# A two-layer kernel: the compressed attention branch made a side job, the first norm scaled by a diagonal on TensorE

## The diff under test

- First norm: VectorE scales the identity by each row's factor (128 x 128), and TensorE multiplies x with that diagonal, so turning and scaling are one matmul; the gain is multiplied on the way out of the bank. The vs values are projected tile by tile between the turns, x and the weights arrive in smaller pieces.
- The two hidden layers of the compressed branch go to the two halves of one bank's partitions, taken in turn; the position rows, windows and bias are done earlier. Blocks are padded from 31 to 32 for each group.
- The rest of the compressed branch is the first side job of attention, ahead of the recurrence's projection, two row tiles at once (128 x 512); attention waits for what it reads, not for the end of the stage.
- The transfers of the recurrence rows are issued with the first small ones, and ScalarE takes two heads' logarithms together, then their exponentials.

```diff
-NB = NG * NC
+NB = 32
...
+def first_norm_vector(dve, K, N):
+    for t in range(TT):
+        norm_stats(dve, K, N, t)
+        dve.wait_ge(K.at(N.name, "scale", t), K.at("ident"))
+        dve.tensor_scalar(N.diag[t][:, :], K.c("ident"), N.st[:, 4 * t + 3:4 * t + 4], ALU.mult).then_inc(*K.done(N.S.dve, N.name, "row", t))
+        if t:
+            first_norm_out(dve, K, N, t - 1)
+    first_norm_out(dve, K, N, TT - 1)
...
+        f = slice(half * 4, half * 4 + 4)
+        dve.wait_ge(K.at(N.name, "turned", t, half))
+        dve.tensor_tensor(N.out[:, f, t * P:(t + 1) * P], norm_bank(K, N, t, half), spread(N.gainT[:, f], P), ALU.mult).then_inc(
+            *K.done(N.S.dve, N.name, "out", t, half, frees=[(N.name, t, half)]))
...
+            i = pe.matmul(b[:, j * P:(j + 1) * P], K.x[:, t, f * P:(f + 1) * P], N.diag[t][:, :])
...
-            pe.wait_ge(before, B.ready())
+            pe.wait_ge(before, B.ready(h))
...
-        B.ready = lambda: K.end(M.S)
+        B.ready = lambda h: [K.at("nsa", "normed", 2 + h % NR), K.at("nsa", "vs", "out"), K.at("nsa", "vw", "out")]
...
+ROW_ORDER = 3, 0, 2, 1
...
+def compressed_tensor(pe, K):
+    M, C, done, at, ring = K.nsa, K.nsa.C, K.done, K.at, "one side bank"
+    for _ in range(4):
+        yield
+    for half in range(2):
+        b, before = K.take(ring, "compressed", "score", half)
+        pe.wait_ge(before, at("compressed", "key", 1))
+        for j in range(2):
+            i = ROW_ORDER[2 * half + j]
+            for r in range(NR):
+                m = pe.matmul(b[:, (j * NR + r) * DH:(j * NR + r + 1) * DH], M.qT[:, r, i * P:(i + 1) * P], C.key[:, :])
+        m.then_inc(*done(C.S.pe, "compressed", "score", half))
+        yield
+        yield
+    for half in range(2):
+        b, before = K.take(ring, "compressed", "turn", half)
+        pe.wait_ge(before, at("compressed", "prob", half))
+        for q in range(4):
+            m = pe.transpose(b[:, q * P:(q + 1) * P], C.p[half][:, q * P:(q + 1) * P], K.c("ident"))
+        m.then_inc(*done(C.S.pe, "compressed", "turned", half))
+        yield
+        yield
+    for n, i in enumerate(ROW_ORDER):
+        b, before = K.take(ring, "compressed", "value", i)
+        pe.wait_ge(before, at("compressed", "copied", n // 2), at("compressed", "v", 3))
+        for q in range(2):
+            lo = (n % 2 * 2 + q) * P
+            m = pe.matmul(b[:, q * 256:(q + 1) * 256], C.pT[n // 2][:, lo:lo + P], C.v[:, :])
+        m.then_inc(*done(C.S.pe, "compressed", "value", i))
...
+def compressed_scalar(act, K):
+    M, C, done, at = K.nsa, K.nsa.C, K.done, K.at
+    head_log_scalar(act, K, M, 5)
+    head_log_scalar(act, K, C, 0, DH)
+    head_exp_scalar(act, K, M, 5)
+    head_exp_scalar(act, K, C, 0, DH)
+    for _ in range(4):
+        yield
+    for half in range(2):
+        act.wait_ge(at("compressed", "less", half))
+        act.activation(C.p[half], C.p[half], ACT.Exp).then_inc(*done(C.S.act, "compressed", "prob", half))
...
+    dve.wait_ge(at("compressed", "bias set"), at("nsa", "bias skewed"), at("nsa", "gate", "out"))
+    for n, i in enumerate(ROW_ORDER):
+        col = P * i + P - CB
+        m = min(NC, col // CS + 1)
+        (pstep, p_), (hstep, h_), _ = M.big[:, :, :].ap
+        first = M.big[:, :, col:col + 1]
+        src = bass.AP(tensor=first.tensor, offset=first.offset, ap=[[pstep, p_], [hstep, NR], [NR * hstep, NG], [-CS, m]])
+        dve.tensor_copy(C.bias[:, n, :].rearrange("p (r g n) -> p r g n", r=NR, g=NG)[:, :, :, 0:m], src).then_inc(
+            *done(C.S.dve, "compressed", "bias", n))
+        dve.tensor_scalar(C.gate[:, n, :].rearrange("p (r g) -> p r g", r=NR),
+                          M.gate[:, i, 0:3 * NH:3].rearrange("p (g r) -> p r g", g=NG), K.c("valid_c")[:, i:i + 1], ALU.mult).then_inc(
+            *done(C.S.dve, "compressed", "gate", n))
+    yield
+    yield
+    head_norm_vector(dve, K, M, 5, M.qT[:, 3, :], M.gains[:, 0:1])
...
+        s, mx = C.p[half], C.st[:, half, 0, :]
+        dve.wait_ge(at("compressed", "score", half), at("compressed", "bias", 2 * half + 1))
+        dve.tensor_tensor(s, K.place.get(("compressed", "score", half), K.banks[0])[:, :],
+                          C.bias[:, 2 * half:2 * half + 2, :].rearrange("p j c -> p (j c)"), ALU.add).then_inc(
+            *done(C.S.dve, "compressed", "biased", half, frees=[("compressed", "score", half)]))
+        dve.wait_ge(at("compressed", "biased", half))
+        dve.tensor_reduce(mx, heads(s), ALU.max).then_inc(*done(C.S.dve, "compressed", "max", half))
+        dve.wait_ge(at("compressed", "max", half))
+        dve.tensor_tensor(heads(s), heads(s), spread(mx, NB), ALU.subtract).then_inc(*done(C.S.dve, "compressed", "less", half))
...
 def nsa_tensor(pe, K):
...
+    first_norm_turn(pe, K, K.n1, 0)
+    b, before = K.take("banks", "nsa", "vs")
+    for t in range(TT):
+        if t + 1 < TT:
+            first_norm_turn(pe, K, K.n1, t + 1)
+        pe.wait_ge(before, at("weights", "nsa vs"), at("n1", "out", t, 1))
+        i = values(b, v, 3 * P, t)
+    i.then_inc(*done(S_.pe, "nsa", "vs"))
...
-    i.then_inc(*done(S_.pe, "nsa", "pe"))
     b, before = K.take("banks", "nsa", "hidden")
-    pe.wait_ge(before)
-    for j in range(2):
-        v1 = K.place["weights", "nsa w1", j][:, :].rearrange("p (m n) -> p m n", m=16)
-        wj = M.win[:, j, :, :, :].rearrange("p g n m -> p (g n) m")
-        pe.wait_ge(at("weights", "nsa w1", j), at("nsa", "window", j, 1))
-        sums(pe, b[0:NB, j * 256:(j + 1) * 256], lambda k: wj[:, :, k], lambda k: v1[:, k, :], CB // 2).then_inc(
-            *done(S_.pe, "nsa", "hidden", j, frees=[("weights", "nsa w1", j)]))
+    v1 = [K.place["weights", "nsa w1", j][:, :].rearrange("p (m n) -> p m n", m=16) for j in range(2)]
+    wj = [M.win[:, j, :, :, :].rearrange("p g n m -> p (g n) m") for j in range(2)]
+    pe.wait_ge(before, at("nsa", "window pad"), [at("weights", "nsa w1", j) for j in range(2)], at("nsa", "window", 1, NG - 1))
+    for k in range(CB // 2):
+        for j in range(2):
+            i = pe.matmul(b[j * DH:(j + 1) * DH, 0:CHID], wj[j][:, :, k], v1[j][:, k, :], start=(k == 0), stop=(k == CB // 2 - 1))
+    i.then_inc(*done(S_.pe, "nsa", "hidden", frees=[("weights", "nsa w1", j) for j in range(2)]))
 
...
+        if r == NR - 2:
+            b, before = K.take("banks", "nsa", "act")
+            pe.wait_ge(before, at("nsa", "hid"))
+            for u in range(2):
+                i = pe.transpose(b[:, u * P:(u + 1) * P], M.hid[:, 3, u * P:(u + 1) * P], K.c("ident"))
+            i.then_inc(*done(S_.pe, "nsa", "act"))
...
+    rwkv_vectors_tensor(pe, K)
+    head_sum_tensor(pe, K, M, 5, S, "inner value banks")
+    head_sum_tensor(pe, K, M.C, 0, DH, "one side bank")
+
     side = Side()
-    side.jobs.append(rwkv_project_tensor(pe, K, range(11)))
+    side.jobs += [compressed_tensor(pe, K), rwkv_project_tensor(pe, K, range(11))]
     attention_tensor(pe, K, M.A, side)
...
+    rwkv_rows_scalar(act, K)
...
+    head_log_scalar(act, K, M, 0)
+    head_log_scalar(act, K, M, 1)
+    head_exp_scalar(act, K, M, 0)
+    head_exp_scalar(act, K, M, 1)
...
+    load(("weights", "nsa kw"), lambda t: [(weight_view(t, 280), w_in[:, :, COL_KW:COL_KW + 280])])
+    load_first_layer(0)
...
+    load_first_layer(1)
...
+    x_rows(0)
+    sp.dma_start(K.consts[:, 0:P], K.consts_dram[:, 0:P]).then_inc(*K.landed(K.ident_in, "ident"))
+    x_rows(1)
+    sp.dma_start(v[:, :, 3 * P:4 * P], w_in[:, :, COL_VS:COL_VS + P]).then_inc(*K.landed(K.vs_in, "weights", "nsa vs"))
+    x_rows(2)
+    x_rows(3)
+    sp.dma_start(v[:, :, 0:3 * P], w_in[:, :, COL_KC:COL_KC + 3 * P]).then_inc(*K.landed(K.w_in[t0.name], "weights", "nsa kc"))
```

More of the change, by code:

```diff
@@ L455, in norm_turn, with first_norm_scalar, first_norm_out, first_norm_turn @@
             i = pe.transpose(b[:, j * P:(j + 1) * P], N.rows[t][:, f * P:(f + 1) * P], K.c("ident"))
+        i.then_inc(*K.done(N.S.pe, N.name, "turned", t, half))
+def first_norm_scalar(act, K, N):
+    act.preload_act_table_set("sqrt_and_others")
+    act.dma_start(N.gainT[:, :], K.w[N.gain_name].rearrange("o (k p) -> p (o k)", p=P), slow=True).then_inc(
+        *K.landed(K.gain_in, N.name, "gain"))
+    for t in range(TT):
+        norm_square(act, K, N, t)
+def first_norm_vector(dve, K, N):
+    for t in range(TT):
+        norm_stats(dve, K, N, t)
+        dve.wait_ge(K.at(N.name, "scale", t), K.at("ident"))
[3 more added lines that the diff above has]
+    first_norm_out(dve, K, N, TT - 1)
+def first_norm_out(dve, K, N, t):
+    dve.wait_ge(K.at(N.name, "gain"))
+    for half in range(2):
[3 more added lines that the diff above has]
+            *K.done(N.S.dve, N.name, "out", t, half, frees=[(N.name, t, half)]))
+def first_norm_turn(pe, K, N, t):
+    for half in range(2):
+        b, before = K.take("banks", N.name, t, half)
+        pe.wait_ge(K.at(N.name, "row", t), before)
+        for j in range(4):
+            f = half * 4 + j
```

(172 more changed lines are left out.)

173 lines of the change are left out of this document (65 added, 108 removed).

## What the kernel has to compute

```python
h = rmsnorm(x, attn_norm_g)
q, k_c, v_c, k_s, v_s, k_w, v_w, nsa_gate, rwkv_in, gate_a, gate_b = split(h @ w_in)
# compressed branch: 31 blocks of 32 tokens, stride 16, each flattened (2048) -> 256 -> 64
kc = rmsnorm(gelu(blocks(k_c) @ cmp_w1_k) @ cmp_w2_k, k_norm_g)
vc = gelu(blocks(v_c) @ cmp_w1_v) @ cmp_w2_v
p_c = masked_softmax(einsum('bgrsd,bgcd->bgrsc', q, kc) + bias_c, dist_c >= 0)
o_cmp = einsum('bgrsc,bcgd->bsgrd', p_c, vc)
# o_slc, o_win: causal attention with a distance bias over k_s, v_s and k_w, v_w
o_a = sigmoid(gate)[0] * o_cmp + sigmoid(gate)[1] * o_slc + sigmoid(gate)[2] * o_win
o_b = rwkv7_mixer(rwkv_in, ...)          # a recurrence on its own projected columns
x = x + merge(o_a, o_b) @ w_out ; x = x + conv_ffn(rmsnorm(x), ...)
# then a second layer: sparse attention, gated linear attention, 32 experts
```

## Baseline

| | |
|---|---|
| time, median of 3 runs | 1820.63 us (1819.99 to 1821.52) |
| the profiled execution, its span | 1825.01 us, 1823.2 us |
| TensorE matmuls, weight loads busy | 1678.9 us (92%), 1077.5 us (59%) |
| VectorE, ScalarE busy | 754.8 us (41%), 545.6 us (30%) |
| chain that ended last | TensorE 87%, VectorE 5%, ScalarE 4%, DMA 2% |
| first norm, projections, hidden layer and queries | 0 to about 127 us |
| the compressed branch's chain | about 127 to 161 us |
| attention with the side job, then the turn of its output | 161.60 to 338.41 us |

### One profiled run, no edit

One profiled execution on the slowest core, in us unless ns is written; L12 is line 12 of the kernel. 1 busy time (PEld: TensorE's weight loads), 2 busy tenths in 40 slices (PEclk: granted clock), 3 DMA queues, 4 the chain that ended last, 5 costly groups with the idle time before them and its releaser, 6 DMA issues.

```text
span 1823.2 us, 25069 instructions
## 1 busy us (share of the span) xinstructions
PE 1678.9 (92%) x10409; PEld 1077.5 (59%) x10411; DVE 754.8 (41%) x1510; ACT 545.6 (30%) x960; POOL 80.7 (4%) x97
## 2 busy tenths in 40 slices
PE   6987999878999998999999999899999949999994
PEld 3645555558966677888888887343744834333331
DVE  2115334565362235554553551393434551222223
ACT  1242233632241133443442431541433301111110
POOL 0000000000000000010110100000000011000001
PEclk9996999988999999999999999899999969999997
DMA  5730130010030432324213142101030457999984
GB/s 164 199 96 13 35 127 1 1 47 3 4 124 26 175 118 82 115 70 139 92 48 125 35 140 98 46 2 46 1 139 0 154 195 278 386 399 396 378 338 167
DMA packets 124857, 228.13 MB, mean 125 GB/s; under 512 B 25196, under 2 KB 75894, under 8 KB 120648
## 3 DMA queue, kind: packets, MB, share of 16 engines
q1 hardware_dynamic: 113596, 202.19, 31.5%
q0 software_dynamic: 5728, 12.63, 2.0%
q10 hardware_dynamic: 5420, 11.71, 1.7%
HBM read 267.36 MB, written 21.01 MB: 158 GB/s over the span
## 4 chain that ended last, share of the span: by engine, by line
PE 87%; DVE 5%; ACT 4%; DMA 2%; issue 1%; POOL 0%; ACTq 0%; POOLq 0%; SPq 0%; DVEq 0%
PE bank L379 19%; PE bank L386 10%; PE bank L384 10%; PE bank L385 10%; PE bank L3150 9%; PE bank L1180 6%; PE bank L3173 5%; PE bank L598 3%; PE bank L1359 2%; PE bank L575 2%; PE bank L2633 1%; PE bank L3131 1%; PE bank L588 1%; PE bank L1404 1%; PE bank L1302 1%
## 5 line engine op out<-in xcount | busy, mean ns | idle before, releaser
L379 PE MATMUL bank<-hT,w 128*128 128x512 f32 (+4 forms) x640 | 205.9, 480 | 8.5 <-DVE dsa_tmp L487 7.5
L384 PE MATMUL bank<-h_hi,cut 128*128 128x512 f32 x464 | 184.6, 398 | 2.4 <-DVE h_lo L442 2.4
L385 PE MATMUL bank<-h_lo,cut 128*128 128x512 f32 x464 | 181.7, 392 | 0.0
L386 PE MATMUL bank<-h_hi,cut 128*128 128x512 f32 x464 | 181.6, 391 | 0.0
L379 PEld LDWEIGHTS bank<-hT,w 128*128 128x128 f32 (+3 forms) x640 | 99.3, 181 | 108.5 <-issue 98.1
L1799 DVE TENSOR_TENSOR cut<-w,cut 128x1024 fp32r<-128x1024 f32 x94 | 110.7, 1222 | 30.6 <-ACT cut L1792 30.6
L1792 ACT ACTIVATE cut<-w 128x1024 fp32r<-128x1024 f32 x94 | 94.0, 1047 | 68.5 <-PE bank L386 65.0
L1180 PE MATMUL bank<-hT,w 128*128 128x512 f32 x224 | 106.0, 612 | 7.2 <-ACT x_res L1195 6.9
L384 PEld LDWEIGHTS bank<-h_hi,cut 128*128 128x128 f32 x464 | 87.8, 189 | 22.4 <-DVE h_lo L442 2.7
L385 PEld LDWEIGHTS bank<-h_lo,cut 128*128 128x128 f32 x464 | 87.7, 189 | 19.9 <-issue 1.7
L386 PEld LDWEIGHTS bank<-h_hi,cut 128*128 128x128 f32 x464 | 87.7, 189 | 18.2
(11 more groups left out here) (525 smaller groups left out, 2643.2 us busy)
## 6 DMA issues: line engine op xcount, KB each, us to landing
wd<-in_w_exp_down SPq DMA_DIRECT2D x48, 1024.0 KB
w<-in_w_exp_gate SPq DMA_DIRECT2D x48, 512.0 KB, 9.7
w<-in_w_exp_up SPq DMA_DIRECT2D x48, 512.0 KB, 11.8
w<-in_w_up SPq DMA_DIRECT2D x22, 1024.0 KB, 7.7
w<-in_w_in SPq DMA_DIRECT2D x6, 2048.0 KB, 8.6
slot_out<-n_h ACTq DMA_DIRECT2D x24, 512.0 KB
w<-in_w_in SPq DMA_DIRECT2D x9, 1024.0 KB, 8.5
w<-in_w_out SPq DMA_DIRECT2D x4, 2048.0 KB, 8.3
```

Source lines behind the costliest of these rows:

```text
L379: i = pe.matmul(out, lhs(k), rhs(k), start=(k == 0), stop=(k == n - 1))
L384: pe.matmul(out, lhsT[0], rhs[0], start=start, stop=False)
L385: pe.matmul(out, lhsT[0], rhs[1], start=False, stop=False)
L386: return pe.matmul(out, lhsT[1], rhs[0], start=False, stop=stop)
```

## Expected

TensorE was taken to bound the kernel, nearly without gaps up to 127 us. First scores 44 us earlier, less what attention gives back, ended attention at about 300 us instead of 338: 38 us less, 1783 us, range 1770 to 1797.

## Measured

The kernel now needs 0.63% less time.

The changed kernel takes 1809.16 us, median of six runs (1806.08 to 1814.27), against 1821.02 us for the kernel before on the same chip (1818.16 to 1823.33): a ratio of 0.9937, 95% interval 0.9926 to 0.9949. That is 12 us faster, where 38 were forecast. The profiled execution of the changed kernel is the fastest of its six; of the 19.2 us by which its span is shorter, 7.0 lie behind attention in code that the change doesn't touch (1477.8 us from the turn of attention's output to the end, against 1484.8), so it is read up to that turn only.

A forecast was written before the change was run, and what follows sets the result against it.

The forecast's parts named there:

- The first norm: Ahead of the first projection: diagonal scaling and vs between the turns start raw 0 at about 24 us, about 5 us gained.
- The hidden layer: Compressed branch before the queries: two halves of 64 columns taken in turn overlap, 7 to 8 us instead of 16.81.
- The q weights: Before the queries: they share full DMA engines with the skewed bias, TensorE waits some 5 us; queries end near 114 us.
- The start of attention: From the queries' end near 114 us to attention's first scores at 117 us rather than about 161.6, 44 us earlier.
- The rounds with projection: Attention's rounds that also carry the recurrence's projection; the forecast names no change in their cost.
- The compressed job in attention's first rounds: Inside attention: some 7 us of matmuls at full clock, 7 us of start-up, 4 us where VectorE carries both jobs.
- 8 and 4 us that go away: In attention: late recurrence wait and half clock at its start, about 8 us; old unfilled tail, some 4 us, partly lost.

## Review

### Why the prediction was right about the way and wrong about the size

The main cause of the measured outcome: the change takes the compressed branch's chain off the path between the queries and attention, 34.6 us before and 7.1 us after, and the stretch ahead of it is 6.0 us shorter, so that attention starts 33.5 us earlier (first scores at 128.15 us instead of 161.60). But 21.2 us of this are given back inside attention, whose length grows from 176.8 to 198.0 us. What is left, 12.2 us at the turn of attention's output, agrees with the measured 12 us. The forecast was 44 us earlier and about 6 us given back. Both steps failed: attention started 11 us later than forecast, and what came back was 15 us more.

- **The first norm: right.** The forecast had the first projection behind vs start at about 24 us; it started at 23.23. Scaling inside the turn and projecting between the turns worked as argued, and the hidden layer started 8.8 us earlier, where about 8 were forecast. A new wait of 2.31 us lies in this stretch: ScalarE copies vs out only at 31.92 us, behind its issues of small transfers, and the last of these, from 27.33 us on, are the recurrence rows that the change moved there to save a wait of 2.00 us in attention. That the wait goes when they stand behind the copy was not tried.

- **The hidden layer: right in duration, worth nothing here.** It was said to need 7 to 8 us by overlapping and took 7.19 us instead of 16.81. The Trainium skill's page "TensorEngine Tiling (Array Packing)", section "When to Use Tiling", says that a left operand with a free dimension of 64 allows twofold column tiling. The trace agrees: the two layers take 7.19 us in turn and 13.33 us one after the other. So 6.1 us of the saving are the overlap; the other 3.5 go mostly with the clock, which was 0.83 in the hidden layer before and 1.00 in both of these. But the q weights end last there, so the overlap bought only waiting: with the overlap taken out the kernel took 1806.98 us, no more than the 1809.16 with it.

- **The q weights: the wait was named, its size was not.** The forecast gave it some 5 us, for DMA engines shared with the bias; TensorE waited 9.60. It did not price the time from the freed buffer to the landing. SyncE issues the eight transfers from 69.72 us on, in 7.63 us, and the last lands 18.2 us after the first issue. Before the change the issues began at 75.48 us and TensorE came to the queries at 96.70, 21.2 us later and without a wait, because the long hidden layer lay between. How the 18.2 us divide between the issues and the shared engines (DMA share 1.10 during the issues, 1.09 behind them) stays open. A second cost was missing: behind the wait the first 32 query matmuls took 16.58 us instead of 14.00, the clock being 0.75 in the idle stretch and 0.85 in the next. The page "TensorE: Matmul & The Clock Gate" of the Trainium skill, section "What's actually happening", says that the clock follows how busy TensorE has been, between 1.2 and 2.4 GHz. The trace agrees: with the q weights loaded early, and so without the idle stretch, the same 32 matmuls ran at 1.00 and took 14.00 us. With this alone, the q weights sent early to the place of x, the kernel took 1798.47 us, 10.7 less than the changed one. Wait and clock together put the end of the queries at 121.05 us where the forecast had 114.

- **The start of attention: missed.** The sum allowed 3 us from the end of the queries to the first scores; it took 7.1, of which TensorE waited 3.81. The wait is for the last head's square: VectorE copies that head out only behind the scaling of the head before it, which waits for ScalarE to load a table (1.28 us) and take an exponential (0.63 us). With the 7 us of the queries this makes the 11 us between the forecast 117 and the measured 128.15.

- **The rounds with projection: assumed unchanged, and wrong by 7.8 us.** This is the step that no sentence of the forecast touched: the rounds were carried over at the price of before. By taking the recurrence vectors' turn out of the side job, the change took an odd step out of it, and each column tile now ends with its round. ScalarE then empties the one side bank, which collects the projection's sums, only behind the next round's exponentials, and TensorE waits 14.7 us in ten waits instead of 6.9. With an empty step put in that place, TensorE waited 6.9 us again, two rounds took 12.93 us as before the change, and the kernel took 1800.03 us, 9.1 less.

- **The compressed job in attention's first rounds: the mechanisms were named, the net was too small.** The forecast set 7 us of matmuls, 7 us of start-up and 4 us of VectorE against 8 and 4 us that go away, 6 us in all. The job's matmuls take 11.14 us. Part of this is the clock: sixteen of its score matmuls took 1.97 us at 1.00 and the next sixteen 3.62 us at 0.50, so that an estimate at full clock from these rows is some 9.5 us. Attention's own matmuls take 5.1 us more than before, since the granted clock is 0.77 over the first 43 us (0.59 over the first 24, so mostly at the lower of its two levels, 1.2 GHz), behind the 3.81 us wait and the gaps of the first rounds. The projection, which before the change began in attention's first 9 us at a granted clock of 0.50, takes 2.6 us less. Idle time outside the side bank's waits does not change, 6.0 us before and after: the waits that come and those that go cancel. Filling the first two rounds with a projection tile moved the turn by 2.0 us only, since the next wait for ScalarE's logarithms came behind it.

With the early q weights and the empty step together the kernel took 1786.54 us: those two losses are 22.6 us. That this lies inside the range forecast, 1770 to 1797, is partly chance: the forecast had allowed for 5 us of waiting for the q weights, and too little for the first rounds.

### What to carry to other kernels

When a stage gets shorter, ask which transfer was hidden behind it, from the moment its buffer is free, its issues included: the saving ends where that transfer does. When a job rides in another's rounds, its step count is part of the design: a step taken out shifts where its tiles end in the round, and so what the engine that empties the bank has in front of it. A job that moves into unfilled rounds isn't free either, so price these rounds from the trace at the clock that their gaps leave.

### What was not expected of the hardware

Issuing a transfer took longer while others were under way: one issue on SyncE took 0.37 us at 46.60 us in the changed kernel, the eight issues of the q weights took 7.63 us there (DMA share 1.10), and 16.57 us (median of one 2.02 us, the longest 3.51) when they were sent at 21 us, behind the other weights (DMA share 1.20). There they cost nothing, as the data was needed only at 79 us. What makes an issue long, these runs do not separate. Code that no variant touches, from the turn of attention's output to the end, took between 1477.0 and 1487.7 us in the profiled executions of these kernels, a scatter as large as the effects studied, so single spans were of no use and stretches of the trace were.
